# Attention steps without a projection: one exponential per key tile, with a wait and a signal of its own

## The edit

A step is in `halved` when it has no projection unit and both its key tiles are whole. In such a step TensorE signals after the scores of the first key tile (`qk0`) as well as after the second (`qk`), ScalarE takes one exponential per key tile, each begun on its own signal, and TensorE waits for each before the value product (and before the bank is overwritten) that needs it. VectorE's sum still waits for the second. Beside that, place 0 gets a new stretch of matmuls on constants, ahead of its first product.

```diff
+        self.halved = {x for x in range(NS) if not self.units_at[x] and self.whole(per[x % SP_][1])}
...
+def pe_warm(C, pe):
+
+    wide = C.ones16[:, :].unsqueeze(1).to_broadcast([128, 4, 128])
+
+    def full(b_):
+        pe_mm(pe, C.psum[:, b_, :].rearrange("p (a b) -> p a b", a=4), C.ones16[:, :], wide, True, True)
+
+    def half(r, b_):
+        pe.e.matmul(C.psum[:, b_, :].rearrange("p (a b) -> p a b", a=4), C.ones16[r:r + 64, :], wide[r:r + 64], start=True,
+                    stop=True, skip_group_check=True, tile_position=(r, 0))
+
+    for _ in range(10):
+        full(7)
+    for _ in range(6):
+        half(0, 6)
+        half(64, 7)
+    for _ in range(3):
+        full(6)
+        full(7)
+        for _ in range(2):
+            half(0, 6)
+            half(64, 7)
...
+    if C.place == 0:
+        pe_warm(C, pe)
...
 def pe_qk(C, pe, take, x):
...
-        take(2 * (x % 2) + p_, (A, ("exp", x)))
+        take(2 * (x % 2) + p_, (A, ("exp0" if x in C.halved and p_ == 0 else "exp", x)))
...
+        if p_ == 0 and x in C.halved:
+            m.then_inc(*T(("qk0", x)))
     m.then_inc(*T(("qk", x)))
...
 def pe_attention(C, pe, take):
...
-        pe.wait_ge(*A.of("exp", x))
+        if x not in C.halved:
+            pe.wait_ge(*A.of("exp", x))
...
         for p_, (j, off, m1) in enumerate(ti):
+            if x in C.halved:
+                pe.wait_ge(*A.of("exp" if p_ else "exp0", x))
...
 def act_attention(C, act):
...
-        act.wait_ge(*T.of("qk", x))
+        act.wait_ge(*T.of("qk0" if x in C.halved else "qk", x))
...
-        if C.whole(ti):
+        if x in C.halved:
+            act.e.activation(out=pt[:, 0, 0:w], in_=C.psum[:, sp, 0:w], func=AF.Exp, scale=ATTN_SCALE).then_inc(*A(("exp0", x)))
+            act.wait_ge(*T.of("qk", x))
+            act.e.activation(out=pt[:, 1, 0:w], in_=C.psum[:, sp + 1, 0:w], func=AF.Exp, scale=ATTN_SCALE).then_inc(*A(("exp", x)))
+        elif C.whole(ti):
             act.e.activation(out=pt[:, :, 0:w], in_=C.psum[:, sp:sp + 2, 0:w], func=AF.Exp, scale=ATTN_SCALE).then_inc(*A(("exp", x)))
```

## The program it belongs to

```python
proj = einsum('bsd,de->bse', rmsnorm(x, g_in), w_in)      # 4096 -> 11776 columns
gB, gC, h, z_conv, c_q, c_kv, k_rope, z_attn = split(proj)
y_conv = gB * causal_short_conv(gC * h, conv_w) * silu(z_conv)
q = rmsnorm(c_q) @ w_uq                   # 16 heads of 128 + 64 (rotary)
k_nope, v = split(rmsnorm(c_kv) @ w_ukv)  # 16 heads of 128 + 128
sc = einsum('bqhd,bkhd->bhqk', q_full, k_full) * 192 ** -0.5
sc = where(key_chunk <= q_chunk, sc, -inf)                # chunks of 64 tokens
attn = einsum('bhqk,bkhd->bqhd', softmax(sc), v) * silu(z_attn)
out = rmsnorm(x + concat(y_conv, attn) @ w_out)
```

## Where the time went without the edit

| | |
|---|---|
| time, median of 3 (lowest, highest) | 2558.77 us (2557.84, 2800.7) |
| the profiled execution: its span | 2567.2 us (core 7, place 3) |
| spans of the 8 cores | 2538.5 to 2567.2 us |
| TensorE busy | 2508.8 us (98%) |
| VectorE busy | 1449.6 us (56%) |
| ScalarE busy | 986.3 us (38%) |
| chain that ended last | PE 81%, DMA 8%, DVE 6%, issue 3%, ACT 2% |
| exponentials over whole pairs | x448, 388.8 us, mean 872 ns |
| idle time of ScalarE before them | 188.5 us, of which 153.6 ended by TensorE |
| idle time of TensorE before the value products | 10.1 us |

### One profiled run, no edit

The page is one execution under the profiler, slowest core; times in us unless marked ns, Lnnn a source line. Parts: engine busy times, 40 slices in busy tenths (PEclk is TensorE's granted clock), DMA queues, the critical chain, the costliest instruction groups (busy, mean ns, idle before and its releaser), DMA issues.

```text
span 2567.2 us, 42190 instructions; the slowest of 8 cores (2538.5 to 2567.2 us)
## 1 busy us (share of the span) xinstructions
PE 2508.8 (98%) x14960; PEld 1354.8 (53%) x14960; DVE 1449.6 (56%) x2245; ACT 986.3 (38%) x1676; POOL 86.0 (3%) x162
## 2 busy tenths in 40 slices
PE   8989999999999999999999999999999999999998
PEld 4545555555455555555556555555555554445443
DVE  4557856566564656456535676667766677211414
ACT  8941000000001655201017667766677676100112
POOL 1000000000000111000000000100100000000000
PEclk9989999999999999999999999999999999999999
DMA  9936667677675678365655633643324002567996
GB/s 228 263 94 198 201 196 211 209 217 212 180 225 132 113 134 133 99 179 182 185 137 93 78 58 58 90 64 62 61 55 75 9 1 88 185 202 205 292 371 205
DMA packets 135024, 383.99 MB, mean 150 GB/s; under 512 B 14496, under 2 KB 37152, under 8 KB 134688
## 3 DMA queue, kind: packets, MB, share of 16 engines
q1 hardware_dynamic: 108416, 297.75, 38.1%
q0 software_dynamic: 24672, 80.37, 19.6%
q10 hardware_dynamic: 1728, 3.15, 0.3%
HBM read 444.21 MB, written 50.92 MB: 193 GB/s over the span
## 4 chain that ended last, share of the span: by engine, by line
PE 81%; DMA 8%; DVE 6%; issue 3%; ACT 2%; SPq 0%; ACTq 0%; DVEq 0%; POOLq 0%
PE ps L618 80%; DMA stg_d<-w_in_t 5%; DVE ws_d L1227 1%; DMA wst_d<-w_ckv 1%; ACT uw_d L996 1%; DVE ACC_d L1227 1%; DMA ust<-w_in_t 1%; DMA ust_d<-w_in_t 1%; DMA XG<-x_own 1%; DVE CC_d L1384 1%; DVE HB_d L1227 0%; ACT HB_d L1208 0%; PE ps L751 0%; DVE QN_d L1227 0%; DVE TQ_d L1227 0%
## 5 line engine op out<-in xcount | busy, mean ns | idle before, releaser
L618 PE MATMUL ps<-XG,ws_d 128*128 128x384 bf16 (+2 forms) x4864 | 878.7, 343 | 12.5 <-DVE ws_d L1227 12.5
L618 PEld LDWEIGHTS ps<-XG,ws_d 128*128 128x128 bf16 x4864 | 475.5, 98 | 412.3 <-issue 19.0
L1227 DVE TENSOR_TENSOR ACC_d<-ACC_d,PT_d 128x768 f32<-128x768 f32 (+4 forms) x496 | 459.3, 931 | 134.3 <-ACT PT_d L1159 111.2
L1227 DVE TENSOR_TENSOR ws_d<-stg_d,g_in 128x1024 bf16<-128x1024 f32 x304 | 360.8, 1219 | 207.2 <-DMA stg_d<-w_in_t 207.0
L1159 ACT ACTIVATE PT_d<-ps 128x928 bf16<-128x928 f32 (+1 forms) x448 | 388.8, 872 | 188.5 <-PE ps L618 153.6
L618 PE MATMUL ps<-QN_d,KH_d 128*128 128x384 bf16 (+3 forms) x976 | 325.4, 335 | 0.0
L618 PE MATMUL ps<-TQ_d,K_d 128*128 128x384 bf16 (+3 forms) x976 | 323.8, 335 | 0.0
L618 PE MATMUL ps<-PT_d,VH_d 128*128 128x384 bf16 (+3 forms) x976 | 248.2, 334 | 10.1 <-ACT PT_d L1159 1.3
L618 PE MATMUL ps<-WC_d,xb_d 128*128 128x512 bf16 (+1 forms) x1664 | 210.8, 286 | 0.0
L618 PE MATMUL ps<-XG,uw_d 128*128 128x384 bf16 (+1 forms) x768 | 145.3, 350 | 8.3 <-ACT uw_d L996 3.8
L618 PEld LDWEIGHTS ps<-WC_d,xb_d 128*128 128x128 bf16 x1664 | 105.3, 98 | 89.8
(11 more groups left out here) (150 smaller groups left out, 1995.8 us busy)
## 6 DMA issues: line engine op xcount, KB each, us to landing
stg_d<-w_in_t SPq DMA_DIRECT2D x304, 512.0 KB, 5.4
WO_d<-wbf SPq DMA_DIRECT2D x128, 512.0 KB, 5.6
wbf<-w_out_t POOLq DMA_DIRECT2D x64, 512.0 KB, 13.4
xb_d<-x_tile POOLq DMA_DIRECT2D x52, 512.0 KB, 7.7
ust<-w_in_t SPq DMA_DIRECT2D x20, 512.0 KB, 15.9
wst_d<-w_ckv SPq DMA_DIRECT2D x16, 576.0 KB, 5.5
ust_d<-w_in_t SPq DMA_DIRECT2D x16, 512.0 KB, 16.4
WQ_d<-w_uq_t POOLq DMA_DIRECT2D x16, 512.0 KB, 5.2
```

The source lines that it names most:

```text
L618: return pe.e.matmul(o, l, r, start=start, stop=stop, skip_group_check=True)
L1227: return dve.e.tensor_tensor(out=o, in0=a, in1=b, op=op)
```

## Forecast, written ahead of the run

TensorE on core 7 at place 3, the last to end, was taken to set the pace. Some 200 steps gaining 0.08 us each, 16 us in all, gave a forecast of 2543 us, range 2536 to 2556.

## Timing with the edit

Faster: a run takes 0.75% less time than it did.

The time goes from 2563.55 us to 2544.49 us (medians of six runs each), a ratio of 0.9925 with a 95% interval of 0.9904 to 0.9946: 19 us less, between 14 and 25. The medians take in executions in which one die ran at a lower clock; the ratio leaves them out.

What follows compares the result with a forecast made beforehand.

Steps and rivals of the forecast that it cites:

- TensorE stalls 0.11 us in each step without a unit: Place 3, steps without a unit: 1.29 us each against 1.18 for six products, the missing 0.11 being the exponential's latency.
- the early start and the first value product's wait for only its half: Split steps: first half begins two products (0.39 us) earlier, first value product needs only it; gain up to 0.11 us each.
- The number of steps: Place 3: 11 such steps in each of 14 heads, about 19 in the next, 28 in the last, some 200.
- The net gain per step: Place 3, steps without a unit: 0.08 us a step after VectorE's and ScalarE's delays, 16 us in all.
- up to 22 us: Place 3: gain over some 200 steps at up to 0.11 us each, before VectorE takes part back.
- VectorE takes part of it back: Split steps: VectorE's sums come every 1.21 us, above TensorE's 1.18, so part of the gain is lost.
- ScalarE's two halves: Split steps: exponentials estimated at 0.56 us per half, 1.12 for two, still under TensorE's 1.18 us.
- The feared slower side: Split steps: ScalarE needs over 1.3 us, 200 steps lose 0.1 each, 2579 us; over 2% slower had chance 0.02.
- The new matmuls at place 0: Place 0: they act on a core with 26 us of slack, so they were given no effect.
- cores 5 and 0 (places 1 and 0) would not stop the gain: Places 1 and 0: at 2549.2 and 2541.3 us they lie 18 and 26 us lower, so they do not cap it.

## Afterwards

### Why the prediction was right, and where steps of it missed

The main cause: in the steps without a projection unit, TensorE no longer stalls 0.11 us for the exponential, since ScalarE now begins it one key tile earlier. On cores 3 and 7 (place 3), which end last, this holds for 185 steps and shortens attention on core 7 from 825.7 to 808.9 us, 16.8 of the 19 us that the time fell by.

- The forecast was 2543 us, with 2536 to 2556 as its range; 2544.49 us was measured, a ratio of 0.9925 (0.9904 to 0.9946). That the two times lie within 2 us of each other is in part luck: the forecast took 16 us off 2558.77, the median of three executions, while the kernel before has a median of 2563.55 in the comparison and lost 19 us.
- That TensorE stalls 0.11 us in each step without a unit, although it counts as busy, because the exponential of both key tiles takes 0.94 us and starts only after the second: this held. Before the change, a step's value products started 1.60 us after its last score product (1955.21 to 1956.81 in the trace); seven products at 0.196 us, 1.37 us, is all that TensorE had to do in between. That span takes in products of two steps, so its excess of 0.23 us is 0.11 a step; the trace shows it as steps of 1.21 and 1.37 us in turn. Such steps took 1.29 us on average before and take 1.176 after. With ScalarE's start alone put back behind both key tiles they took 1.22 us, and attention took 815.6 us; with TensorE's joint wait for both halves put back as well, 1.32 us and 832.4 us.
- Which part carries it: the prediction named both the early start and the first value product's wait for only its half. With the early start kept and TensorE waiting for both halves, attention took 809.4 us, so the start suffices; the tile-by-tile wait adds 0.5 us to it, though alone it brings 10.1.
- The number of steps was put at some 200, with 11 in each of 14 heads, 19 in the next and 28 in the last; 185 are split, 10 in each of 14 heads, then 17 and 28. The net gain per step was put at 0.08 us; it is 16.8 / 185 = 0.091. The two errors nearly cancel: 16 us forecast, 16.8 measured. That the sum came out is luck too.
- The gain before anything is taken back, "up to 22 us", was well sized. Step by step against the trace before, the split steps of core 7 take 20.9 us less in all. With VectorE adding only 64 of the columns of each half in the split steps, attention took 804.1 us, 21.6 us under the 825.7 of before; this has that run's lighter VectorE in it, so it is a bound.
- That VectorE takes part of it back held roughly in size (22 less 16 us, against 4 to 5) and failed in manner. The prediction reasoned that sums every 1.21 us would hold back steps of 1.18 us. They do not: with sums every 1.21 us the steps still ran at 1.176, and VectorE falls behind, as the ring of four buffers allows. The lag is paid where the run of split steps ends: TensorE's wait for the masking memset went from 1.0 to 6.8 us, and to 0.2 us with VectorE's sums cut short. With those sums attention is 4.8 us shorter; against the trace before, the step ahead of the first block's last value product is 3.9 us longer in all heads together, which is what the change itself loses there.
- ScalarE's two halves were put at 1.12 us. The second starts 0.45 us after the first and takes 0.55, so a pair takes 1.00 us and ScalarE has more room than thought.
- The feared slower side, ScalarE as the limit at over 1.3 us a step, did not come. Nearest to it is the kernel with two instructions, late start and joint wait, at 1.32 us a step and a ratio of 1.0023; what limits it is latency, as ScalarE did the same work in steps of 1.176 us.
- The new matmuls at place 0 were given nothing. With them alone the ratio was 0.9993 (0.9974 to 1.0011), and attention on core 7 took 825.7 us as before. In the kernel after the change they start at 10.43 us on core 0 and push its first real product from 12.7 to 20.2 us; by the last product of that stage 3.2 us of the delay were left (230.5 instead of 227.3 us). Whether they cost the time anything now that core 0 ends beside core 7 was not measured.
- That cores 5 and 0 (places 1 and 0) would not stop the gain was reasoned from their slack of 18 and 26 us, as if they stayed at 2549.2 and 2541.3 us. Core 5 did not stay: 105 of its steps are split, its attention goes from 564.1 to 552.5 us, and its span from 2549.2 to 2532.2 us. At 2549.2 it would now be the last core. Core 0, with 4 split steps, held only just: it spans 2539.9 us and core 7 2540.0. A further gain at place 3 alone would move the time little: with VectorE's sums cut short core 7 spanned 2533.5 us, and the time was 2542.60 us, set by core 0 at 2541.0.
- Not settled: the time fell by 19 us and attention by 16.8. The interval of 14 to 25 us holds both, and the start of attention on core 7 differs by up to 10 us between executions, so no second cause is needed, and none was isolated.

### What to carry to other kernels

In a software pipeline of one step's depth, take the time from the producer's last product to the consumer's first, and compare it with the work in between; if it is longer, start the middle engine on the part that is ready. Here that was worth 16.3 of the 16.8 us, even with a joint wait for both parts. Two instructions with neither an earlier start nor a wait for each part lost 6.7 us; with the wait for each part alone they brought 10.1. Then look at the next engine in the ring: a lag that buffers hid in mid-run was paid at the first point where another engine waited for it directly, here a mask. And see whether the change shortens the cores next in line as well, as it did here, or whether they cap the gain.

### What the runs showed of the hardware

Two exponentials of 464 columns, back to back on ScalarE, start 0.45 us apart though one takes 0.56: the pair lasts 1.00 us, against 0.94 us for one instruction of 928 columns, so a split costs 0.06 us, although the two durations add up to 1.11. The Trainium skill, "ScalarE: Activation LUTs", section "What ACT_TABLE_LOAD costs", states 186 ns plus 0.833 ns per column for one with immediate scale and bias, and an overlap of about 93 ns back to back. By that page an estimate of the pair is 2 x 572 - 93 = 1051 ns; the trace shows 1.00 us, slightly less, and the trace decides.

TensorE's granted clock was 1.00 in the stretch from 1500 to 1600 us both before and after, so short stalls of 0.1 us in a step cost it no clock there, and their removal gave none back.
